# Order of the attention turn, a projection tile ahead, and spread transfers in a hybrid decoder layer on eight cores

**Profile.** One profiled execution on the slowest core, in us unless ns is written; L12 is line 12 of the kernel. 1 busy time (PEld: TensorE's weight loads), 2 busy tenths in 40 slices (PEclk: granted clock), 3 DMA queues, 4 the chain that ended last, 5 costly groups with the idle time before them and its releaser, 6 DMA issues.

```text
span 2489.7 us, 39168 instructions; the slowest of 8 cores (2463.0 to 2489.7 us)
## 1 busy us (share of the span) xinstructions
PE 1936.1 (78%) x10948; PEld 974.5 (39%) x10948; DVE 1521.3 (61%) x3668; ACT 1192.0 (48%) x2402; POOL 157.7 (6%) x264
## 2 busy tenths in 40 slices
PE   4887778768887468888788888888887888888774
PEld 0444444435444233433333433433433433343332
DVE  4435446656666135665775775775776676676676
ACT  2446756656766445534533534524434534443440
POOL 0000000000000100100200100110110010010020
PEclk8888888989899679989998999999999998999987
DMA  9644357766756742261271272162253244135223
GB/s 232 164 140 140 119 94 111 114 92 107 115 92 115 148 136 82 86 203 68 86 239 66 93 235 80 69 213 109 71 192 129 86 164 159 69 136 187 83 81 125
DMA packets 166959, 313.11 MB, mean 126 GB/s; under 512 B 61152, under 2 KB 112608, under 8 KB 148320
## 3 DMA queue, kind: packets, MB, share of 16 engines
q1 hardware_dynamic: 129680, 286.95, 36.5%
q0 software_dynamic: 37072, 23.66, 9.1%
HBM read 279.31 MB, written 71.70 MB: 141 GB/s over the span
## 4 chain that ended last, share of the span: by engine, by line
PE 52%; ACT 14%; DMA 12%; DVE 11%; issue 10%; DVEq 1%; ACTq 0%; SPq 0%; POOLq 0%; POOL 0%
PE pj L530 8%; PE pj L749 7%; PE pj L569 6%; PE pj L528 6%; DMA wst<-wbf 5%; DMA od<-Ot 3%; PE pj L728 3%; PE pj L739 3%; ACT Pb L1021 3%; PE pj L882 3%; DMA stg<-w_ada 2%; ACT PT L1030 2%; PE pj L549 1%; DVE u L1390 1%; PE pj L767 1%
## 5 line engine op out<-in xcount | busy, mean ns | idle before, releaser
L569 PE MATMUL pj<-wst,hT_all 128*128 128x512 bf16 x1024 | 273.0, 415 | 1.9 <-DVE t L1231 1.0
L749 PE MATMUL pj<-hT,wst 128*128 128x512 bf16 x1024 | 265.4, 387 | 5.1 <-ACT gmT L1084 2.8
L528 PE MATMUL pj<-hT,wst 128*128 128x512 bf16 x1024 | 236.4, 385 | 39.1 <-DMA wst<-wbf 28.8
L530 PE MATMUL pj<-wst,hT 128*128 128x512 bf16 x768 | 204.4, 420 | 45.2 <-DMA wst<-wbf 24.1
L1021 ACT ACTIVATE Pb<-sm,Ot 128x256 bf16<-128x256 f32 (+1 forms) x384 | 181.4, 474 | 85.8 <-DVE Ot L1329 80.4
L1329 DVE CUSTOM_DVE_ANT_0 sm<-b,mask_b 128x256 f32<-128x256 f32 (+1 forms) x384 | 128.8, 391 | 141.4 <-PE b L666 50.1
L1228 DVE TENSOR_TENSOR t<-pj,cosT 128x512 f32<-128x512 f32 x128 | 88.5, 691 | 151.1 <-PE pj L569 148.4
L528 PEld LDWEIGHTS pj<-hT,wst 128*128 128x128 bf16 x1024 | 97.9, 99 | 160.8 <-issue 58.3
L739 PE MATMUL pj<-wst,mT 128*128 128x512 bf16 x512 | 135.5, 404 | 30.9 <-DVE u L1390 25.8
L1367 DVE SCALAR_TENSOR_TENSOR cacc<-xmT,convw,cacc 128x512 f32<-128x512 bf16 x192 | 144.3, 752 | 20.4 <-DVE cacc L1367 0.5
L569 PEld LDWEIGHTS pj<-wst,hT_all 128*128 128x128 bf16 x1024 | 102.2, 105 | 112.9 <-issue 34.6
(11 more groups left out here) (203 smaller groups left out, 3744.5 us busy)
## 6 DMA issues: line engine op xcount, KB each, us to landing
wst<-wbf SPq DMA_DIRECT2D x128, 1024.0 KB, 5.3
od<-Ot SPq DMA_DIRECT2D x96, 260.0 KB, 3.9
...
```

The costliest lines, as they stand in the source:

```text
L528: m = e.matmul(ps, w[:, k, c0:c0 + 128], g.hT[:, k, :], start=k == 0, stop=k == 7)
L530: m = e.matmul(ps, g.hT[:, k, lhs_tokens], w[:, k, :], start=k == 0, stop=k == 7)
L569: m = e.matmul(ps, g.hT_all[:, k, t * P:(t + 1) * P], w[:, k, :], start=k == 0, stop=k == 7)
L749: m = e.matmul(ps, w[:, k, j % 4 * 128:(j % 4 + 1) * 128], g.hT[:, k, :], start=k == 0, stop=k == 7)
```

**Timings so far.**

| what | us |
|---|---|
| two timed runs | 2488.76 and 2575.65, median 2532.2 |
| the profiled execution | 2491.22 |
| its span, slowest core (core 2) | 2489.7 (cores 2463.0 to 2489.7) |
| busy in the span | PE 1936.1, DVE 1521.3, ACT 1192.0, POOL 157.7 |

**Reference program.**

```
h = layer_norm(x) * (1 + scale) + shift            # scale, shift, gate = silu(c) @ w_ada + b_ada
q_a, k_a, v_a, z_a, x_m, z_m, o_m, g_a, g_m = split(h @ w_in)
q, k = rope(q_a) * 128**-0.5, rope(k_a)            # 12 query heads, 4 key heads of 128
o_g, lse_g = dilated_window_attention(q[g], k, v)  # groups (128,1), (512,4), (2048,16)
o_att = sum(softmax(lse) * o_g)
y_att = (o_att * silu(z_a)) @ w_pa
xc = silu(causal_conv(x_m))                        # 4 taps
qm, km, vm = xc @ w_qm, xc @ w_km / 16, x_m @ w_vm # per head of 256
log_i, log_f = gates(qm, km, vm)
hm = mlstm_chunkwise(qm, km, vm, log_i, log_f)     # chunks of 128, state carried
hm = layer_norm(sigmoid(o_m) * hm) * mh_norm_w + skip_m * xc
y_m = (hm * silu(z_m)) @ w_pm
merged = sigmoid(g_a) * y_att + sigmoid(g_m) * y_m
y = layer_norm(alpha * x + gate * (merged @ w_out)) * ln_g + ln_b
```

**Patch.** The attention turn becomes `scores(G + 1); fill(before); values(G - 1); p_transposes(G); fill(after)` on PE and `exp(G + 1); fill(before); o_copy(G - 1); p_copy(G); fill(after)` on ACT, and each of the four exponentials waits for its own masked tile. V loads of stages 2 to 7 move from SP to POOL's queue. POOL's first weight loads wait for five slices of w_ada. At the end of the attention the loads of weights, h and broadcast rows are issued at quads 84, 86, 87 to 89, 93 and 95, and DVE waits for the gate row at the GATE tiles. In the merge two OM tiles come in front of the gate sums, the OUT tiles are split four and four with four GA tiles between, the load of MO goes behind ZA's weights, x loads and y stores are spread over several places of SP's queue, the halves of `og_transposes` come after chunks 1 and 2, the last two `out_final` are moved (one into chunk 3 ahead of the hidden rows, one behind the PA tiles), and the convolution activations on ACT come one tile later. The diff, cut to its changed lines:

```
         return [None, None] + gates[4 * t:4 * t + 4]
-    return ([("OUT", a - 1, c, r) for c in range(2) for r in range(4)] + gates)[6 * t:6 * t + 6]
+    rows = [("OUT", a - 1, c, r) for c in range(2) for r in range(4)]
+    return (rows[:4] + gates[:4] + rows[4:] + gates[4:])[6 * t:6 * t + 6]
...
         order += [(("ZA", a, r), "A") for r in range(4)]
+        order += [(("OM", a, 0, t), "A") for t in range(2)]
         for i in range(8):
-            order += [(("QKM", a, 2 * i), "A"), (("QKM", a, 2 * i + 1), "A"), (("OM", a, i // 4, i % 4), "A")]
+            order += [(("QKM", a, 2 * i), "A"), (("QKM", a, 2 * i + 1), "A")]
+            if i < 6:
+                order += [(("OM", a, (i + 2) // 4, (i + 2) % 4), "A")]
...
         if a:
-            seq += [(a - 1, CK_OUT0), (a - 1, CK_OUT1)]
-        seq += [(a, ck) for ck in (CK_GA0, CK_GA1, CK_GM0, CK_GM1, CK_PA)]
+            seq += [(a - 1, CK_OUT0), (a, CK_GA0), (a - 1, CK_OUT1)]
+        else:
+            seq += [(a, CK_GA0)]
+        seq += [(a, ck) for ck in (CK_GA1, CK_GM0, CK_GM1, CK_PA)]
...
         s.vl = [sem("d_v_load%d" % i) for i in range(3)]
+        s.vlp = [sem("d_v_load_pool%d" % i) for i in range(3)]
...
         if q % 4 == 0:
-            e.wait_ge(s.vl[q // 4], 16 * (st + 1))
+            if st < 2:
+                e.wait_ge(s.vl[q // 4], 16 * (st + 1))
+            else:
+                e.wait_ge(s.vlp[q // 4], 16 * (st - 1))
...
             scores(G + 1)
-        if G:
-            values(G - 1)
...
         fill(before)
+        if G:
+            values(G - 1)
...
             m.then_inc(s.pj)
+
+    def om_tile(a, i):
+        project(("OM", a, i // 4, i % 4), weights(a, CK_OM0 + i // 4), 0, slice(i % 4 * P, (i % 4 + 1) * P))
...
-    def og_transposes(a):
+    def og_transposes(a, half):
...
             e.wait_ge(s.em, 16 * a)
-        for half in range(2):
-            if half:
-                e.wait_ge(s.ogc, 2 * a + 1)
-            for i in range(8):
-                m = e.transpose(g.tA[:, i * 128:(i + 1) * 128],
-                                g.og[:, 2 * half + i // 4, i % 4 * 128:(i % 4 + 1) * 128], g.ident_b[:])
-            m.then_inc(s.ogt)
+        if half:
+            e.wait_ge(s.ogc, 2 * a + 1)
+        for i in range(8):
+            m = e.transpose(g.tA[:, i * 128:(i + 1) * 128],
+                            g.og[:, 2 * half + i // 4, i % 4 * 128:(i % 4 + 1) * 128], g.ident_b[:])
+        m.then_inc(s.ogt)
...
             project(("ZA", a, r), w, 0, slice(r, BLK, 4))
+        om_tile(a, 0)
+        om_tile(a, 1)
...
             qkm_tiles(a, 2 * i, 2 * i + 2)
-            w = weights(a, CK_OM0 + i // 4)
-            project(("OM", a, i // 4, i % 4), w, 0, slice(i % 4 * P, (i % 4 + 1) * P))
+            if i < 6:
+                om_tile(a, i + 2)
...
             chunk_steps(a, t)
-            if t == 1:
-                og_transposes(a)
+            if t in (1, 2):
+                og_transposes(a, t - 1)
...
         st, q = divmod(G, 12)
-        e.wait_ge(s.sma, 4 * G + 4)
...
         for jj in range(4):
+            e.wait_ge(s.sma, 4 * G + jj + 1)
...
         before, after = slot_keys(G // 12, G % 12)
-        if G:
-            o_copy(G - 1)
...
         fill(before)
+        if G:
+            o_copy(G - 1)
...
             e.mul(g.qkmT[1][:, 2 * h + ec, :], ps, 1.0 / 16.0).then_inc(s.apj)
+
+    def om_sigmoid(a, i):
+        c, t = divmod(i, 4)
+        e.activation(g.om[:, t, c * 512:(c + 1) * 512], full(("OM", a, c, t)), AF.Sigmoid).then_inc(s.apj)
...
             zm_silu(a, j)
-            if j in (0, 1, 3, 4, 6, 7):
-                conv_silu(a, (0, 1, 0, 2, 3, 0, 4, 5)[j])
+            if j in (1, 2, 4, 5, 7):
+                conv_silu(a, (0, 0, 1, 0, 2, 3, 0, 4)[j])
...
             e.activation(g.zs[:, r, :], full(("ZA", a, r)), AF.Silu).then_inc(s.apj)
-            if r % 2:
-                conv_silu(a, 6 + r // 2)
+            if r in (0, 2):
+                conv_silu(a, 5 + r // 2)
+        conv_silu(a, 7)
+        if a:
+            e.wait_ge(s.dh, 64 * a)
+        om_sigmoid(a, 0)
+        om_sigmoid(a, 1)
...
         e.activation(g.mgE[:], g.mgE[:], AF.Exp).then_inc(s.mge)
-        if a:
-            e.wait_ge(s.dh, 64 * a)
...
             qkm_copy(a, 2 * i + 1)
-            e.activation(g.om[:, i % 4, i // 4 * 512:(i // 4 + 1) * 512], full(("OM", a, i // 4, i % 4)),
-                         AF.Sigmoid).then_inc(s.apj)
+            if i < 6:
+                om_sigmoid(a, i + 2)
...
             fill_out(f[5])
-            if t == 1:
-
-                if a:
+            if t in (1, 2):
+
+                half = t - 1
+                if a and half == 0:
                     e.wait_ge(s.pj, POS[("PA", a - 1, 7)] + 1)
-                for half in range(2):
-                    e.wait_ge(s.ogt, 2 * a + half + 1)
-                    for r in range(2):
-                        m = e.copy(g.ogT[:, :, 2 * half + r:BLK:4],
-                                   g.tA[:, r * 512:(r + 1) * 512].rearrange("p (h j) -> p h j", h=4))
-                    m.then_inc(s.ogc)
+                e.wait_ge(s.ogt, 2 * a + half + 1)
+                for r in range(2):
+                    m = e.copy(g.ogT[:, :, 2 * half + r:BLK:4],
+                               g.tA[:, r * 512:(r + 1) * 512].rearrange("p (h j) -> p h j", h=4))
+                m.then_inc(s.ogc)
...
         ps = full(("GATE", i))
+        e.wait_ge(s.const[12], 16)
...
                 e.tensor_scalar(g.sbc[:, k, :], g.ones_f, g.gatec[:, k:k + 1], None, ALU.mult).then_inc(s.dset2)
-            e.wait_ge(s.const[12], 16)
...
             fill_out(f[3])
+            if a and t == 3:
+                out_final(a - 1, 2)
...
                 out_stats(a - 1)
-            if a and t > 1:
-                out_final(a - 1, 2 * t - 4)
-                out_final(a - 1, 2 * t - 3)
+            if a and t == 2:
+                out_final(a - 1, 0)
+                out_final(a - 1, 1)
...
             e.tensor_tensor(g.mT[:, j, :], ps, g.gT[0][:, j, :], ALU.mult).then_inc(s.dpj)
+        if a:
+            out_final(a - 1, 3)
...
+    e.wait_ge(s.ada, 5)
...
     head_weights(1, range(4))
-
+    def v_load(st, grp):
+        h, half = divmod(st, 2)
+        src = g.vd[h, half * HALF:(half + 1) * HALF, :]
+        dst = g.Vr[st % 3]
+        if grp == 0:
+            e.dma_start(out=dst[:, 0:16, :], in_=src.rearrange("(t p) d -> p t d", p=P)).then_inc(s.vlp[0], 16)
+        elif grp == 1:
+            e.dma_start(out=dst[:, 16:32, :].rearrange("p (n r) d -> p n (r d)", n=4),
+                        in_=src.rearrange("(n i r) d -> i n (r d)", n=4, r=4)).then_inc(s.vlp[1], 16)
+        else:
+            e.dma_start(out=dst[:, 32:48, :].rearrange("p c d -> p (c d)"),
+                        in_=src.rearrange("(i c) d -> i (c d)", c=16)).then_inc(s.vlp[2], 16)
+
+
+    for h in range(4):
+        e.wait_ge(s.vst[h], 16 * NBLK)
     for G in range(12, 88):
+        if G < 84 and G % 4 == 1:
+            e.wait_ge(s.pv, G)
+            v_load(G // 12 + 1, G % 12 // 4)
...
             e.wait_ge(s.vst[h], 16 * (4 if st == 0 else 8))
-            if st > 1:
-                e.wait_ge(s.pv, 12 * (st - 1))
...
                     v_load(1, grp)
-        elif st < 7 and q in (1, 4, 7):
-            v_load(st + 1, q // 3)
...
             load_weights(0)
+        if G == 86:
             load_weights(1)
-            for i, (dst, src) in enumerate(late):
-                e.dma_start(out=dst, in_=src).then_inc(s.const[10 + i], 16)
+        if 87 <= G < 90:
+            dst, src = late[89 - G]
+            e.dma_start(out=dst, in_=src).then_inc(s.const[99 - G], 16)
+        if G == 93:
+            load_weights(2)
+        if G == 95:
+            load_weights(3)
...
-    def x_load_again(a):
-        for t in range(4):
-            if a:
-                e.wait_ge(s.y[t], 16 * a)
-            e.dma_start(out=g.xr[t][:], in_=g.x[rows(a, t), :]).then_inc(s.xr[t], 16)
-
-    def y_store(a):
-        for t in range(4):
-            e.wait_ge(s.dfin, 28 * a + 20 + 2 * t + 2)
-            e.dma_start(out=g.y[rows(a, t), :], in_=g.xr[t][:]).then_inc(s.y[t], 16)
+    def x_load_again(a, t):
+        if a:
+            e.wait_ge(s.y[t], 16 * a)
+        e.dma_start(out=g.xr[t][:], in_=g.x[rows(a, t), :]).then_inc(s.xr[t], 16)
+
+    def y_store(a, t):
+        e.wait_ge(s.dfin, 28 * a + 20 + 2 * t + 2)
+        e.dma_start(out=g.y[rows(a, t), :], in_=g.xr[t][:]).then_inc(s.y[t], 16)
...
     for i, (a, ck) in enumerate(W_SEQ):
-        if i > 1:
+        if i > 3:
             load_weights(i)
-        if i == 1 or ck == CK_ZM1 and a:
+        if i == 1 or ck == CK_ZA and a:
...
             h_load(a + 1)
-        if ck == CK_XM1 and a > 1:
-            y_store(a - 2)
-        if ck == CK_PM1:
-            if a == NBLK - 1:
-                y_store(a - 1)
-            x_load_again(a)
-    y_store(NBLK - 1)
+        if ck == CK_PA and a:
+            y_store(a - 1, 0)
```

(17 more changed lines are left out.)

**Outcome.** Run time went down by 5.2%.

The kernel after takes 2355.8 us in the median of 11 runs; before, timed beside it, took 2496.4 us in 10. The ratio is 0.948 (95% interval 0.943 to 0.952): faster by some 5%. In some runs of either kernel the cores of one die show a lower granted clock and take longer; they are in the two medians and not in the ratios given here. The profiled execution of after has a span of 2356.3 us, against the 2489.7 that the prediction started from. The forecast of 2340 lies 16 us under the median. That the sum came out so close is partly luck: attention stages 1 to 7 gave 42 us less than forecast, and merge blocks 1 to 6 gave 48 more.

The account below looks back on a forecast made before the run. The prediction took a chain of short waits between engines, not one engine, to bound the kernel. Its terms -14 - 5 - 52 - 24 - 19 - 39 = -153 from 2491.2 us gave 2338, said as 2340, range 2270 to 2430.

Parts of the forecast that it names:

- Start, -14: Kernel start: holding back POOL's V and head weight loads lets w_ada land earlier, 10.8 to 16.4 us, taken as 14.
- Stages 1 to 6, -52: Attention: the new turn hides PE's and ACT's waits, 6.17 to 5.45 us a quad over 72 quads; ends -84 and -20.
- p = (13.2 + L) / 4: Attention stages 1 to 6: quad time p set by the loop through one result buffer, L the store's landing; 4.3 at 3.9.
- Last stage, -24: Last attention stage: gate row wait gives 15, the store's wait 7, the turn 4, first XM tile loses 2; ends -12, -30.
- -19: From attention into merge: PE's 21.6 us wait for weights goes, 2 to 3 lost at the convolution; ends -10 and -22.
- Blocks 1 to 6, -5: Merge blocks: waits of 10.1 us go, new waits at OM0's weights and a shorter tail come; net -4.9 a block, ends -10, +2.
- 1: Rival, attention stages 1 to 6: stores landing at 9 to 12 us eat the gain, p 5.6 to 6.3; 2392 us, chance 0.17.
- 2: Rival, attention: V loads on POOL spare nothing, the eight store waits of 28.4 us stay; 2368 us, chance 0.06.
- 3: Rival, merge: it gives nothing, OM0's weights land 9 late and the tail costs 3.8 more; 2375 us, chance 0.12.
- 4: Rival: 1 and 3 together, with the last attention stage and the transition giving half; 2448 us, chance 0.07.
- 5: Rival, attention: slower than before, store landing sets the turn, at 21 us a quad takes 8.55; 2561 us, chance 0.04.
- 6: Rival, attention: more than forecast, the clock rises with stalls gone and PE sets 5.0 us a quad; 2290 or less, chance 0.08.

Follow-up runs that it names:

- e4: After, with the load of w_if and five small constants on SP moved behind the second block's x loads; ratio to before 0.949.
- e2: After, with the attention turn of before on PE, ACT and in the exponentials' wait; ratio to before 0.959, stages 1 to 6 at 431.5 us.
- e1: After, with a quad's extremes and sums in a small ring of their own, outside the result tile being stored; 2288.7 us, ratio to before 0.924.
- e11: After, with both halves of the og transposes, and ACT's copies with them, behind chunk 1 again; ratio to before 0.945.
- e5: After, with DVE's out_final calls where they stood in before, ahead of the gate products for PA; ratio to before 0.953, blocks 1 to 6 at 185.8 us.
- e3: After, with the 18 V loads of stages 2 to 7 back on SP in front of the stores; ratio to before 0.949.

**Why the prediction was right, and where it was not.**

The total and the direction were right. By its own steps:

**Start, -14: -9.5.** Holding back POOL's loads did what was said and more: 18.1 at the first x tile. 8.6 came back behind it. The prediction had no term for that. By the medians of marks over the eight cores the gain is 18.2 at the first V product, 16.3 at the first head product (which on most cores waits for the last piece of the held-back weights), 12.1, 11.9 and 11.5 at ACT's first X tiles of blocks 1 to 3, and 9.9 at the first O. The issue of 20.88 us on SP holds up the x loads of block 1, and e4 gets 3.6 back there; but none of that is left at the first O. So this issue alone is not the cause of the 8.6, and what takes the rest stays open.

**Stage 0, -5: -4.1.** Right.

**Stages 1 to 6, -52: -23.** The mechanism of the turn was right: ACT's wait before O and PE's before the products went. By e2 the turn's share of the 23 is 14 (21 on one chip). The term "I count 0.3 us a quad" for the stores' slack failed. The prediction had the loop p = (13.2 + L) / 4 and put the median landing into it. DVE's waits for stores reached 107.6 us, above the 60 named as the sign of being wrong. A landing of 5.5 at the median would give 4.7 a quad by the formula; it was 5.8. Both inputs were too low: over the cores of after the way from a quad's first mask to the end of its O takes 14.8 to 15.3 us in the mean, where the prediction had 13.2 for it, and the mean landing in these stages is 5.8 to 6.3. With 15.2 and 6.1 the formula gives 5.3. The rest is put down to bursts, which is argued and not shown: DVE's masks were held for up to 14.6 us at once, and ACT and PE stood behind them. e1 puts the price of the whole coupling at 76 us, 69 on one chip.

**Last stage, -24: -10.5, and -19: -18.7.** The gate row's wait went, and ZM's weights came in time. Two terms of the stage failed: the store's 11.6 was to shrink by 7 and became 30.1, and the first XM tile was to wait 2 for its input and waited 9.7 for its weights. The forecast took waits away one by one and had no term for what the new order of transfers, at a DMA share of 0.87, does to the stores.

**Block 0, -4: +5.4.** Its ZM to QKM piece grew from 23.0 to 32.8 us; PE waits 6.3 there for OM0's weights, where the prediction had named no wait over 5 on weights behind the attention, and two OM tiles were moved in. With the statistics apart the block takes 161. Why it is the attention's change that shortens it was not tried.

**Blocks 1 to 6, -5: -13.** The piece to QKM and the next together give -1.9: ZA's and ZM's waits went, OM0's of 3.8 came exactly as forecast. The chunks give -4.1 where -3.7 was in the sum, but not by its terms: the -2.7 for the og transposes is worth nothing alone (e11). A part of it is PE's own work at a higher granted clock: over six such stretches of core 2 before and core 7 after PE is busy 68.7 and 66.4 us for the same 385 matmuls, as in these two windows, and over all cores 68.4 and 66.9:

```profile
1343.00:1426.20 83.20, 69.11 (x386) 34.09 (x385) 57.12 (x155) 43.62 (x76) 9.94 (x14) 0.96 0.22 77
```

```profile
1268.60:1346.90 78.30, 65.97 (x384) 33.03 (x385) 61.37 (x160) 43.20 (x76) 9.50 (x14) 1.00 0.21 75
```

The term "-0.4" for out_final was mis-sized: two calls, four operations of 1284 ns, stood ahead of PA and not one call; without the edit the wait for mT is back, 5.3 a block, and 3.4 of that came back elsewhere, 1.9 net (e5). The loss of 2.8 put down for the shorter tail of QKM never came: that piece is 5.0 shorter, of which two OM tiles moved ahead and the wait of 1.6 for the last convolution are the known part. What the changed order of OUT and GA0 gives by itself was not tried, and the last block's -7.4 for the -5 forecast was not taken apart.

**Rivals.** 1 was half right: the stores did eat much of the attention's gain, at a quad time inside its 5.6 to 6.3, but by bursts and a longer loop and not by landings of 9 to 12. 2 was right that V loads on POOL spare the stores nothing (e3 against e4), but the store waits did not stay at 28.4, they grew to 107.6. 3, 4 and 5 did not happen. 6 did not happen in after, but e1 is what it described: with the stalls gone the clock is 0.98, PE is busy 92% of the time, and a quad takes 4.74 us.

**Signs.** As named: ACT's wait for products before O, the wait on the gate row, OM's new wait and none for the attention transposes; the blocks went below the 190 named, to 182. Not as named: 5.8 us a quad (5.2 to 5.7), a wait of 6.3 for weights in block 0 (none over 5 after the attention), and the 107.6.
